# Low parts of layer 1's down weights through an adding DMA, and moved modulation units, shift columns and value turns

### What is the reference?

```python
for layer in range(2):
    mod = silu(cond) @ w_mod[layer] + b_mod[layer]      # one row for each of the two groups
    sh1, sc1, g1, sh2, sc2, g2 = split(mod, 6)
    h = rms_norm(x) * norm_mix[layer] * (1 + sc1) + sh1
    y = hybrid_mixer(h, ...) if layer == 0 else attention_mixer(h, ...)
    x = x + g1 * y
    h = rms_norm(x) * norm_ffn[layer] * (1 + sc2) + sh2
    u = dwconv3(h @ w_up[layer])                         # three taps along the tokens
    a, val = split(u, 2)
    x = x + g2 * ((silu(a) * val) @ w_down[layer])
```

### What was edited?

ScalarE writes the negative rounded weights into `w_lo` for the 24 units of layer 1's down stages, GpSimd issues a DMA that adds the raw weights to them, waits for it and gives the low part free. Four modulation units go from `up10` to `up02`, with the parts that are summed behind them. The low parts of the two shift columns become two further columns of the high operand, which VectorE adds up. The order of ScalarE's and VectorE's work around the end of QKV and the start of attention changes, with the place of the output projection's second split. In the first two units of a down stage, the number of the second unit's tiles that run ahead of the first unit's last one is K - 4.

```diff
--- before.py
+++ after.py
@@ -129,6 +129,7 @@
     ffn_stages(1)
     KOF = [s.K for s in order for _ in range(s.M)]
     UNITS = len(KOF)
+    SUMMED = [s.u0 + r for s in order if s.name[:3] == "dn1" for r in range(s.M)]
 
 
     tp_base, tpf_base, n, full = {}, {}, 0, 0
...
@@ -333,7 +334,8 @@
         def for_units(eng, s, body, step=4, peel=0, look=2):
             n = 0
             while step * (n + 1) <= s.M and all(
-                s.u0 + step * n + r + look < UNITS and KOF[s.u0 + step * n + r + look] == s.K for r in range(step)
+                s.u0 + step * n + r + look < UNITS and KOF[s.u0 + step * n + r + look] == s.K
+                and s.u0 + step * n + r + look not in SUMMED for r in range(step)
             ):
                 n += 1
             if n < peel + 2:
@@ -367,16 +369,33 @@
             if i >= MA + 2:
                 act.wait_ge(S("pe_unit"), b - 1 + 4 * j)
             act.wait_ge(S(f"w_in{b % RAW}"), 16 * ((b - MA) // RAW + 2) + 16 * j)
+            if b in SUMMED:
+                act.activation(w_lo[:, i % 2, 0:n], raw[:, b % RAW, 0:n], ACT.Copy, scale=-1.0).then_inc(S("w_neg"), 1)
             act.activation(w_hi[:, i % 2, 0:n], raw[:, b % RAW, 0:n], ACT.Copy).then_inc(S("w_hi"), 1)
 
         def low_split(eng, b, j=0):
 
-            if b >= UNITS:
+            if b >= UNITS or b in SUMMED:
                 return
             n, i = KOF[b] * 128, b
+            if b - 1 in SUMMED:
+                eng.wait_ge(S("w_lo"), b - MA)
             eng.wait_ge(S("w_hi"), i + 1 - MA + 4 * j)
             eng.tensor_tensor(w_lo[:, i % 2, 0:n], raw[:, b % RAW, 0:n], w_hi[:, i % 2, 0:n].bitcast(F32),
                               SUB).then_inc(S("w_lo"), 1)
+
+        HALVES = (0, HALF), (HALF, TOK)
+
+        def pool_sums(pool):
+
+            for m, b in enumerate(SUMMED):
+                n = KOF[b] * 128
+                pool.wait_ge(S("w_neg"), m + 1)
+                pool.dma_start(w_lo[:, b % 2, 0:n], raw[:, b % RAW, 0:n], accum_op=ADD).then_inc(S("w_sum"), 16)
+                pool.wait_ge(S("w_sum"), 16 * (m + 1))
+                pool.wait_ge(S("w_lo"), b - MA)
+                pool.wait_ge(S("w_hi"), b - MA + 1)
+                pool.memset(landed[:, :], 0.0).then_inc(S("w_lo"), 1)
 
         def pe_tile(pe, s, r, k, i, f, X, low=None, high=None):
 
@@ -386,7 +405,7 @@
                 for hh in range(2):
                     if high and n == 0:
                         pe.wait_ge(*high[hh])
-                    c0, c1 = X[2][hh]
+                    c0, c1 = X[2][hh] if n < 2 else HALVES[hh]
                     last = pe.matmul(pj(f, c1 - c0)[:, hh, :], w[:, i % 2, k * 128:(k + 1) * 128], v[:, k, c0:c1],
                                      start=(k == 0 and n == 0), stop=(k == s.K - 1 and n == 2))
             return last
@@ -418,7 +437,7 @@
             if len(units) == 1:
                 steps = [(0, k) for k in range(K)]
             elif ready[0] == "hid_ready":
-                m = 4 if units[0][0].name[:3] == "dn0" else 2
+                m = K - 4
                 steps = [(0, k) for k in range(K - 1)] + [(1, k) for k in range(m)] + [(0, K - 1)] + [(1, k) for k in range(m, K)]
             elif norm:
                 steps = [(0, k) for k in range(K)] + [(1, k) for k in range(K)]
@@ -433,6 +452,8 @@
                 if k == 0:
                     pe_begin(pe, s, r)
                 low = None
+                if norm and (n, k) == (0, 0):
+                    pe.wait_ge(S("h_ready"), ready[1] + 1)
                 if n == 0:
                     low = (S(ready[0]), ready[1] + k + 1)
                     if ready[0] == "h_ready":
...
@@ -541,7 +561,7 @@
 
         QA = 8
         PARTS_OF = {"modA": (0, 16, ((0, 0),)), "modB": (16, 24, ()), "modC": (24, 48, ((0, 1),)),
-                    "modD": (48, 64, ((1, 0),)), "modE": (64, 88, ((1, 1),)), "modF": (88, 96, ())}
+                    "modD": (48, 64, ((1, 0),)), "modE": (64, 92, ((1, 1),)), "modF": (92, 96, ())}
 
         def macc(q):
             if q < QA:
@@ -856,7 +876,7 @@
 
             dve.wait_ge(S("shift_hi"), DEFERRED.index(name) + 1)
             for g, at in enumerate((TOK, TOK + 1)):
-                dve.tensor_tensor(XS[name][1][:, :, at:at + 1], shift_of(name, g), XS[name][0][:, :, at:at + 1].bitcast(F32), SUB)
+                dve.tensor_tensor(XS[name][0][:, :, at + 2:at + 3], shift_of(name, g), XS[name][0][:, :, at:at + 1].bitcast(F32), SUB)
 
         def act_scaled(act, name, k):
 
@@ -893,7 +913,8 @@
 
             evac_wait(dve, s, r, j)
             dve.wait_ge(S("prod_free"), PROD0[s.name] + r + 4 * j)
-            dve.tensor_copy(prod[:, TOK:GAP], pj(s.f0 + r, HALF + 2)[:, 1, HALF:HALF + 2])
+            sums = pj(s.f0 + r, HALF + 4)[:, 1, HALF:HALF + 4]
+            dve.tensor_reduce(prod[:, TOK:GAP], sums.rearrange("p (a g) -> p g a", g=2), AX.X, ADD)
             dve.tensor_tensor(two(prod[:, 0:TOK]), pj(s.f0 + r), two(rstd[:, 0:TOK]), MUL).then_inc(tp_read(s, r), 1)
 
         def act_shifted(act, s, r, j, out, to):
@@ -1013,8 +1034,8 @@
 
         LATE = [("wo_ret", r) for r in range(3)]
         for n, k in enumerate((8, 8, 4)):
-            LATE += [(f"up0{n}", r) for r in range(1, 2 * PARTS[n] if n < 2 else 4, 2)] + [(f"dn0{n}", r) for r in range(k)]
-        LATE += [("up10", r) for r in range(1, 2 * PARTS[0], 2)]
+            LATE += [(f"up0{n}", r) for r in range(1, 2 * PARTS[n] if n < 2 else 12, 2)] + [(f"dn0{n}", r) for r in range(k)]
+        LATE += [("up10", r) for r in range(1, 8, 2)]
         EARLY = 32
         assert len(LATE) == 80 - EARLY
 
@@ -2084,15 +2105,15 @@
                     pe_turn(pe, i - 1)
 
         def act_qkv(act):
-            def chain(i):
-                if i in CHAIN:
-                    m = CHAIN.index(i)
-                    tp_full(act, tpf_base["qkv"] + i)
-                    if m:
-                        act.wait_ge(S("qk_red"), m)
-                    act.activation(sqb[:, :, :], TP, ACT.Square).then_inc(S("qk_sq"), 1)
-                    act.wait_ge(S("qk_red"), m + 1)
-                    act.activation(astat[:, 1, :], astat[:, 0, :], ACT.Sqrt, bias=eps, scale=1.0 / AD).then_inc(S("qk_root"), 1)
+            def squares(i):
+                tp_full(act, tpf_base["qkv"] + i)
+                if i:
+                    act.wait_ge(S("qk_red"), i)
+                act.activation(sqb[:, :, :], TP, ACT.Square).then_inc(S("qk_sq"), 1)
+
+            def roots(i):
+                act.wait_ge(S("qk_red"), i + 1)
+                act.activation(astat[:, 1, :], astat[:, 0, :], ACT.Sqrt, bias=eps, scale=1.0 / AD).then_inc(S("qk_root"), 1)
 
             act.wait_ge(S("ld_kpast"), 16)
             act.activation(K2h[:, :, 1, :], kpast[:, :, :], ACT.Copy).then_inc(S("kp_hi"), 1)
@@ -2103,11 +2124,17 @@
                     act_split(act, s.u0 + r + 2)
                 if i >= 2:
                     act.wait_ge(S("tp_full"), tpf_base["qkv"] + i - 1)
+                if i == 10:
+                    squares(9)
+                if i == 11:
+                    act_put0(act)
                 act_shifted(act, s, r, 0, sT3[:, i % 2, :], (0, 128))
-                if i >= 10:
+                if 1 <= i < 10:
+                    squares(i - 1)
+                if 1 <= i < 11:
+                    roots(i - 1)
+                if i == 10:
                     act_split(act, s.u0 + r + 2)
-                if i >= 1:
-                    chain(i - 1)
                 if 2 <= i < 4:
                     act.wait_ge(S("roped"), i - 1)
                     act.dma_start(o["k"][:, (i - 2) * 128:(i - 1) * 128], kout[:, i - 2, :]).then_inc(S("st_k"), 16)
@@ -2144,11 +2171,14 @@
             for i, (name, r) in enumerate(QKV):
                 s = stages[name]
                 dve_product(dve, s, r)
-                low_split(dve, s.u0 + r + 2)
+                if i < 10:
+                    low_split(dve, s.u0 + r + 2)
                 if i == 1:
                     dve_mod(dve, "modE", MA // 4 + 4)
                 if 1 <= i < 11:
                     chain(i - 1)
+                if i == 10:
+                    low_split(dve, s.u0 + r + 2)
                 if i >= 2:
                     for n in flips_of(i - 2):
                         if n < 9:
@@ -2202,6 +2232,10 @@
             pe.wait_ge(S(f"pj_read{f % 2}"), f // 2 + 1)
             pe_turn(pe, 10)
             pe_scores(pe, 0)
+
+        def act_put0(act):
+            tp_full(act, tpf_base["att"] + at_turn(0))
+            act.activation(PT[:, 0, :, 0, :], TP, ACT.Copy).then_inc(S("tp_read"), 1)
 
         def act_probs(act, n):
             act.wait_ge(S("at_m"), n + 1)
@@ -2318,10 +2352,11 @@
                 act.activation(ha_hi[:, 2 * g:2 * g + 2, chunk(c)], osb[:, u % 2, :].rearrange("p (m t) -> p m t", m=2),
                                ACT.Copy).then_inc(S("at_hi"), 1)
 
-            put(0)
             probs(1)
             for n in range(N_ATT + 12):
                 u = n // AR - 2
```

(18 more changed lines are left out.)

### Where does the old version spend its time?

One profiled execution on the slowest core, in us unless ns is written; L12 is line 12 of the kernel. 1 busy time (PEld: TensorE's weight loads), 2 busy tenths in 40 slices (PEclk: granted clock), 3 DMA queues, 4 the chain that ended last, 5 costly groups with the idle time before them and its releaser, 6 DMA issues.

```text
span 1957.2 us, 33173 instructions
## 1 busy us (share of the span) xinstructions
PE 1888.7 (97%) x13269; PEld 1804.0 (92%) x13269; DVE 1311.2 (67%) x2131; ACT 865.5 (44%) x1473; POOL 116.3 (6%) x105
## 2 busy tenths in 40 slices
PE   7999999999999999999999999899999989999999
PEld 4998799999988999999999998766799989999999
DVE  5555946666878688788886867665557863663663
ACT  4645743222445465135235345555535531441551
POOL 0001200000010000000000045311100000000000
PEclk9999999999999999999999999899999989999999
DMA  8221013434312233433432332100023322222222
GB/s 310 87 75 39 16 60 130 151 132 159 100 62 87 77 117 118 150 108 113 148 105 74 101 100 66 37 1 1 1 67 106 118 65 76 75 67 83 74 69 73
DMA packets 57066, 175.96 MB, mean 90 GB/s; under 512 B 7552, under 2 KB 9472, under 8 KB 56832
## 3 DMA queue, kind: packets, MB, share of 16 engines
q1 hardware_dynamic: 55152, 172.17, 27.0%
q10 hardware_dynamic: 1808, 2.36, 0.3%
HBM read 170.05 MB, written 4.46 MB: 89 GB/s over the span
## 4 chain that ended last, share of the span: by engine, by line
PE 86%; DVE 7%; ACT 4%; issue 2%; DMA 1%; SPq 0%; POOL 0%; DVEq 0%; ACTq 0%
PE ps L390 73%; PE ps L2228 2%; PE ps L2243 2%; PE ps L978 1%; PE ps L2196 1%; ACT w_hi L370 1%; DVE w_lo L378 1%; DVE PT L2360 1%; PE ps L1413 1%; DVE x L993 1%; PE ps L2195 1%; PE ps L1400 1%; DMA x<-in_x 1%; PE ps L1424 1%; ACT yv L1860 1%
## 5 line engine op out<-in xcount | busy, mean ns | idle before, releaser
L370 ACT ACTIVATE w_hi<-raw 128x1024 fp32r<-128x1024 f32 (+1 forms) x221 | 230.5, 1043 | 605.3 <-PE ps L390 604.8
L378 DVE TENSOR_TENSOR w_lo<-raw,w_hi 128x1024 fp32r<-128x1024 f32 (+1 forms) x221 | 270.4, 1223 | 315.9 <-ACT w_hi L370 315.1
L390 PE MATMUL ps<-h_hi,w_hi 128*128 128x320 f32 x1392 | 321.7, 312 | 9.2 <-DVE x L993 4.6
L390 PE MATMUL ps<-h_lo,w_hi 128*128 128x320 f32 x1392 | 317.8, 309 | 2.5 <-DVE h_lo L782 1.3
L390 PE MATMUL ps<-h_hi,w_lo 128*128 128x320 f32 x1392 | 317.0, 309 | 0.0
L390 PEld LDWEIGHTS ps<-h_hi,w_hi 128*128 128x128 f32 x1392 | 231.1, 188 | 15.5 <-issue 5.6
L390 PEld LDWEIGHTS ps<-h_lo,w_hi 128*128 128x128 f32 x1392 | 232.5, 188 | 3.8 <-DVE h_lo L782 2.2
L390 PEld LDWEIGHTS ps<-h_hi,w_lo 128*128 128x128 f32 x1392 | 232.6, 188 | 0.0
L390 PE MATMUL ps<-ya_hi,w_hi 128*128 128x320 f32 (+1 forms) x896 | 207.9, 313 | 0.0
L390 PE MATMUL ps<-ya_hi,w_lo 128*128 128x320 f32 (+1 forms) x896 | 206.0, 311 | 0.0
L390 PE MATMUL ps<-ya_lo,w_hi 128*128 128x320 f32 (+1 forms) x896 | 205.9, 311 | 0.0
(11 more groups left out here) (309 smaller groups left out, 3005.1 us busy)
## 6 DMA issues: line engine op xcount, KB each, us to landing
raw<-in_ffn_up SPq DMA_DIRECT2D x88, 512.0 KB, 3.5
raw<-in_hyb_in SPq DMA_DIRECT2D x49, 512.0 KB, 4.0
mrawB<-in_w_modB SPq DMA_DIRECT2D x48, 512.0 KB, 4.4
mrawA<-in_w_modB SPq DMA_DIRECT2D x64, 256.0 KB, 2.7
raw<-in_ffn_down SPq DMA_DIRECT2D x32, 448.0 KB, 3.3
raw<-in_hyb_out SPq DMA_DIRECT2D x16, 512.0 KB, 4.3
raw<-in_ffn_down SPq DMA_DIRECT2D x16, 512.0 KB, 3.5
modw<-in_w_modA SPq DMA_DIRECT2D x12, 512.0 KB, 12.8
```

The source lines that it names most:

```text
L370: act.activation(w_hi[:, i % 2, 0:n], raw[:, b % RAW, 0:n], ACT.Copy).then_inc(S("w_hi"), 1)
L378: eng.tensor_tensor(w_lo[:, i % 2, 0:n], raw[:, b % RAW, 0:n], w_hi[:, i % 2, 0:n].bitcast(F32), SUB).then_inc(S("w_lo"), 1)
L390: last = pe.matmul(pj(f, c1 - c0)[:, hh, :], w[:, i % 2, k * 128:(k + 1) * 128], v[:, k, c0:c1], start=(k == 0 and n == 0), stop=(k == s.K ...
```

### How long did it take before?

| what | before |
|---|---|
| median of 3 runs | 1963.2 us (1959.69 to 1964.21) |
| the profiled execution | 1958.96 us |
| its span in the trace | 1957.2 us |
| TensorE busy (matmuls) | 1888.7 us, 97% |
| VectorE busy | 1311.2 us, 67% |
| ScalarE busy | 865.5 us, 44% |
| GpSimd busy | 116.3 us, 6% |

### What happened to the run time?

Change in run time: -0.25%.

The changed kernel takes 1956.35 us as the median of 12 runs (1953.01 to 1961.33), against 1962.26 us for the kernel before in 12 runs: the ratio is 0.9975, 95% interval 0.9965 to 0.9984. It is faster, by about half of what was forecast. The span of the profiled execution goes from 1957.2 to 1953.2 us.

A forecast was written before the change was run, and what follows sets the result against it. TensorE, busy 97% of the span, was taken to bound the kernel nearly everywhere, so only its holes could be won. The sum was 1963.2 - 9.5 - 3.3 + 2 = 1952.4 us; predicted 1952 us, range 1943 to 1968 us.

The forecast's parts named there:

- gains of 12.8 us: Whole kernel: 9.5 us from layer 1's first up stage plus 3.3 us at the hand-over from QKV to attention.
- a charge of 2 us: Layer 1's down stages: low parts through the adding DMA nearly hidden; 2 us charged with the first units of each stage.
- The modulation wait: End of layer 1's first up stage: 8.9 us wait and some 0.7 us of slow matmuls; 9.5 us taken back.
- The hand-over to attention: QKV to attention: a weight unit's two splits leave the way, first value turn sooner; 2.3 us, about 1 us of clock.
- The shift columns: Wider shift columns of the high operand: near neutral, two more columns in 1,926.
- The adding DMA's duration: Layer 1's down low parts: 5 us if reading both operands makes it so, against 3.5 or 3.3 us for plain loads.
- The time it had to hide in: Layer 1's down stages: buffer free one unit ahead, 7.06 or 6.2 us, against a way of about 6.3 us.
- The rival: Layer 1's down units: adding DMA 7.0 and 6.6 us, stalls of 0.6 and 0.85 us; near 1969 us; slower: 0.21.
- VectorE's saved subtractions: Layer 1's down low parts: VectorE's saved 1.22 us splits lie off the path, so no gain was counted.

### Why was the prediction right in direction and wrong in size?

The measured outcome, 5.9 us less by the medians, is a gain of some 20 us of which the adding DMA for layer 1's down weights took back some 15. With VectorE making those low parts again and all else left as changed, the kernel took 1940.8 us instead of 1956.35. The forecast was 1952 us: gains of 12.8 us, and a charge of 2 us for the DMA at the first units of each stage. That charge is the step that failed. The forecast held the way of the low part against the time of a whole unit, where the first units leave it about half of that, and the DMA cost some 15 us in place of 2.

The forecast's gains were too small as well, by some 7 us. That the kernel still became faster is luck: with gains of 12.8 us and 15 us for the DMA it would have become about 2 us slower, an estimate from these numbers. By the stages in the traces the missing gains are mostly two terms that the forecast put at nothing, 2.9 us in six up stages and 2.8 us at the heads of four down stages (below).

- **The modulation wait.** The forecast took back 8.9 us of waiting and about 0.7 us of slow matmuls at the end of layer 1's first up stage. That stage became 9.6 us shorter with the whole change and 9.1 us with the move of the four modulation units alone, which gave 10.9 us by the medians (ratio 0.9952, 0.9936 to 0.9969). It was a little more than forecast since the down stage behind the wait also ran at full clock, 56.4 us instead of 57.9. The part was ready 57 us earlier, the time of eight weight units of that stage, where the forecast spoke of four; 9 us were needed.
- **The hand-over to attention.** The forecast was 2.3 us for work moved out of the way and 1 us of clock. QKV and attention became 3.4 us shorter, 1.5 us of it TensorE's idle time and 1.9 its busy time, so the sum came out and its two parts less so, which is some luck. No run had this part alone, but the traces of all four kernels that have it show 267.2 to 270.0 us there, and those of the two without it 273.3 and 274.4.
- **The shift columns.** The forecast called them near neutral. Layer 1's second and third up stages became 0.45 us shorter each (99.7 to 99.2 us), and stayed at 99.7 us where only the modulation units had moved. All six up stages of the two layers show 0.4 to 0.6 us of this, 2.9 us together. Why two columns more take less time no run shows.
- **The order of tiles.** The forecast had no term for it. In a down stage some tiles of the second unit run ahead of the first unit's last tile. In the four stages of seven tiles their number became three, from four in layer 0 and two in layer 1. With VectorE making the low parts these stages are 0.6 to 0.8 us shorter than before, 2.8 us together, and waits of 0.5 to 0.8 us at their heads are gone. No run had this part alone.
- **The adding DMA's duration.** The forecast assumed about 5 us for it, from no row, and about 6.3 us for the whole way from ScalarE's negative copy to GpSimd's release. In the undisturbed units it landed in 4.3 or 4.6 us and the way took 5.6 to 6.3 us. The assumption came out close, and so did the conclusion for a stage's later units: the way is hidden, or nearly, behind a unit of 7.0 or 6.2 us. The Trainium skill ("DMA: Bandwidth & Descriptors", the section on the anatomy of a DMA on GpSimd's path) gives about 2.0 us plus the bytes over 436 GB/s for a DMA issued there; an estimate from that for 512 KB is 3.2 us. The trace's adding DMA of 512 KB takes 4.6 us, so for this kind the measurement decides.
- **The time it had to hide in.** The forecast said that a buffer comes free one unit ahead of its use, and charged the first units of each stage with 2 us in all. That holds for the later units only. In the first two units of a down stage TensorE goes through their tiles interleaved, to cover the wait for the last hidden tile, and the change itself let it go further into the second unit before the first one ends: K - 4 tiles, four of eight or three of seven, instead of two. So the first unit's buffer, which the third unit's low part needs, comes free with four tiles of the second, 3.5 us, left for a way of 5.6 to 6.2 us and some 0.2 us of signals. Three holes of 2.9, 2.3 and 2.5 us follow. With the second units' 0.5 to 0.7 us, and 3.0 us later in the second and third stages, the waits came to 12.5 us. The way by VectorE, a copy of 1.04 us and a subtraction of 1.22 us, fitted into the same gap where VectorE made the low parts again. Two runs show that it is the gap: with the third unit of each stage alone given back to VectorE 10.3 of the 15.5 us returned, and with two tiles left instead of four the three waits became 4.7, 4.1 and 4.2 us and the kernel 7.6 us slower than the changed one. Each tile less thus cost 0.9 us. By that, with the old order, which left six or five tiles, the three holes would have been 1.1, 1.4 and 1.6 us: an estimate, as no run had the adding DMA with the old order.
- **The rival, an adding DMA of twice a plain load in all units,** with 1969 us, was not what happened: most of the loss is at the heads of the stages, where both parts of the change meet. Four of the 24 adding DMAs did take 6.4 to 7.3 us, about twice a plain load. Each was issued 0.1 to 0.3 us behind a load of the next weights, as GpSimd's release of a low part also starts that load, and three of the four behind one of the three holes, where GpSimd had the next adding DMA waiting.
- **VectorE's saved subtractions** were rightly left out of the sum. VectorE is busy for 20.6 of the 49.4 us of a down stage when it makes the low parts, and TensorE does not wait.

### What carries over to other kernels?

A longer way for an operand is not priced by the steady period of its loop alone: go to the places where the order of work is special (the first units of a stage, an interleaving, a tail), find the last reader of the buffer and count what the bound engine still has to do from there to the first use. An order that runs ahead to cover one wait shortens the time that another has: here it cost nothing while the low part took a short way, and made the holes of the longer way worse. And taking work off an engine that is busy for 40% of a stage bought nothing here, while every hole that its replacement made on the bound engine was paid for in full, some of them partly again through the clock. Last, a change of several parts is worth one run for each part: a gain that no term stood for hid a good part of the loss.

### What did the runs show of the hardware that was not expected?

- The adding DMA within the chip's on-chip memory, 128 rows of 4 KB or 3.5 KB, lands in 4.6 or 4.3 us from its issue, 1.0 or 0.9 us more than a plain load from HBM of the same size (3.6 and 3.4 us).
- In the three kernels with adding DMAs, 12 of 69 took 5.2 to 7.3 us. All of these ran beside a load of the next down weights. All seven that were issued 0.1 to 0.3 us behind such a load took 6.1 to 7.3 us. Of those beside a load that had been issued 0.9 us or more before, most took 4.2 to 4.8 us and five 5.2 to 6.5. That the common start sets it was not tried by itself.
- GpSimd's row of the adding DMA is 0.87 us long, while its data land 4.2 us or more after its start: by the row alone the way would seem 3.4 us shorter than it is. The Trainium skill ("Perfetto Trace Analysis", the section on DMA instructions from GpSimd) states that the end of such a row is the end of descriptor generation and not of the transfer; the trace agrees, with 0.87 against 4.3 us.
- TensorE's clock fell to 0.50, its level of 1.2 GHz, at some single holes and not at others of like length. In the changed kernel it was at 0.50 for 3.4 us from 0.4 us after the hole of 2.93 us on, and stayed at 1.00 after those of 2.33 and 2.45 us. With VectorE back for the third units, it was at 0.50 for 3.4 us from 1.3 us after a hole of 1.90 us on. With two tiles left, the first pair of matmuls was slow at once (0.90 us instead of 0.56) after holes of 4.71 and 4.21 us, and from 1.0 us later on after one of 4.10 us. So the length of a hole alone does not tell whether the clock falls.
